# Compression layers of a hybrid decoder layer in two column strips, with six weight slots in the front and a later split of tile 0's rows

## The chip, the cores and the metric

The kernel runs on one core of one Trainium2 chip. The metric is the time of one execution on the device in microseconds (us). Five engines run beside each other: TensorE (PE; its weight loads are told apart as PEld), VectorE (DVE), ScalarE (ACT), GpSimd (POOL) and SyncE (SP), which here issues the plain DMAs. Each engine takes its instructions in the written order, and they meet at semaphores.

## What is computed

One decoder layer over 512 tokens of width 1024, then a retrieval of experts:

```python
xn = rms_norm(h, ln1[l])
proj = xn @ w_in[l]
c_h, c_b, c_c, q, kc, vc, ksl, vsl, kwn, vwn, g = jnp.split(proj, SPLIT_POINTS, axis=-1)
conv_out = c_b * short_conv(c_c * c_h, conv_w[l])
kc_c = compress_blocks(r(kc), cmp_pos_k[l], cmp_k_w1[l], cmp_k_w2[l])
vc_c = compress_blocks(r(vc), cmp_pos_v[l], cmp_v_w1[l], cmp_v_w2[l])
attn_out = nsa(q, kc_c, vc_c, r(ksl), r(vsl), r(kwn), r(vwn), gates)
mix = jnp.concatenate([rms_norm(conv_out, gn_conv[l]), rms_norm(attn_out, gn_attn[l])], axis=-1)
h = h + mix @ w_out[l]
h = h + peer(rms_norm(h, ln2[l]), peer_wq[l], peer_subkeys[l], peer_u[l], peer_v[l])
return rms_norm(h, ln_f)

def compress_blocks(k, pos, w1, w2):      # 31 blocks of 32 tokens, 2 groups of 64 channels
    flat = ...                            # (31, 2, 2048)
    return jax.nn.gelu(flat @ w1) @ w2    # w1 (2048, 256), w2 (256, 64)
```

`peer` takes, for each token and each of 8 heads, the best 16 of 128 keys on two sides and the best 16 of their 256 sums, and for the 128 experts so found a row of `u` and a row of `v`, each 1024 wide: 512 x 128 x 8 KB, 537 MB, gathered from HBM.

## The kernel before, in words

**The front** runs once for all four tiles of 128 tokens. `x` is normed and turned; then TensorE multiplies it with 22 weight pieces of 512 KB (`channels`, `tokens`), each cut by ScalarE (`split_hi`, L866) and VectorE (`split_lo`, L1447) into two fp32r parts, into a ring of three pairs `w_parts`. The pieces come through the tensor `stream` with four slots; SP's helper `piece` (L740) loads piece n into slot n % 4 and waits for what releases piece n - 4: the `split_lo` of a split piece, or TensorE's `stream_used` of a piece that it reads itself. `STREAM1` is their order: four key and value pieces, four of q, two of v, then h0, c0, b0 of the convolution, the eight pieces of the compression's first layers (`w1k0..3`, `w1v0..3`), and the nine other convolution pieces.

On TensorE the order is: the projections (L1099, L1110), the gates `gt` (L1133), the hidden layer of the keys, `hidden(0)` (L1148), the turn of the gates (L1080), the hidden layer of the values, `hidden(1)`, then the convolution's first channels `conv(0)`, `conv(1)`, the turn of the hidden rows (L1172), `conv(2)`, the second layers (L1180, L1187), and from there tile 0's attention heads between the convolution's other nine products. A hidden layer is 16 products of a 128 x 62 stationary operand (`kvb`) with a 128 x 256 moving one (a quarter of a w1 piece), in fp32, which the trace shows as two matmul records each. Both write partitions 0 to 61 of a PSUM bank. VectorE and ScalarE then make the gelu (`hx`, `ht`, L1494 to L1505, L901).

**The plan.** From tile 0's attention on, each engine follows a list of gaps (`first_plan`, `put(gap, engine, step)`); inside a gap an engine's steps run in the order in which they were put. `x2_hi` (three ScalarE copies, L1002 to L1004) and `x2_lo` (two VectorE subtractions, L1729 and L1730) lay tile 0's normed rows out in `xcat`, from which TensorE spreads a token's row over the partitions (`spread_x`, L1364). `pq`, `pq_out`, `ps` and `ps_out` make the key scores of a head (L1314, L850, L1328, L850); `keys`, `cand`, `place` and `gates` are VectorE's top-k of a head; `q_turn` (L1275, L1277) and `q_out` (L1635) turn two heads' indices, on which the first gathers of POOL wait (`idx_ready`, L836). `START` = 22 is the last gap before the gathers.

**The gathers** then run for 512 groups of 128 rows, beside the dot products (L1754), the sums of the values (L1345: four 32-column strips of `acc`, each fed by a slot of its own) and the next tiles' front work.

Of the kernel before, what the change touches and what calls it, by code (L numbers as in the profile page):

```python
# [58 lines left out]
SELS = 3  # L59
SLOTS = 4  # L60
# [53 lines left out]


def wq_plan():


    holds = {slot: None for slot in range(WQ_SLOTS)}
    filled = {slot: sum(n % SLOTS == slot for n in range(N1)) if slot < SLOTS else 0 for slot in range(WQ_SLOTS)}  # L120
    oldest = list(range(SLOTS, WQ_SLOTS)) + [n % SLOTS for n in range(N1 - SLOTS, N1)]
    replaces = {n % SLOTS: ("phase1", n) for n in range(N1 - SLOTS, N1)}
# [52 lines left out]
def first_plan():  # L175
# [261 lines left out]
def wide_order():  # L437

    names = ["kc", "vc", "ks", "kw", "q0", "q1", "q2", "q3", "va", "vb", "gt", "hidk", "hidv", "kcc", "vcc"]
    for gap in AHEAD + [gap for tile in INSIDE for gap in tile]:  # L440
# [22 lines left out]
def turn_order():  # L463

    names = ["gt", "hid"]
    for gap in AHEAD:
# [12 lines left out]
def layer(nc, A, out):  # L479
    WIDE, TURN, wq = wide_order(), turn_order(), wq_plan()  # L480
    with ExitStack() as ctx:
# [80 lines left out]
        def probsT_of(t):  # L562
# [56 lines left out]
        w2v = flat[:, 7680:7808].rearrange("p (h n) -> p h n", h=2)  # L619
        hx = flat[:, 4112:4624].rearrange("p (a h) -> p a h", a=2)  # L620
        ht = flat[:, 4624:5136].rearrange("p (a h) -> p a h", a=2)
        hidk = flat[:, 15616:15744].rearrange("p (h g n) -> p h g n", h=2, g=GROUPS)
# [12 lines left out]
        w_out_in = [sem(f"w_out_in{i}") for i in range(2)]  # L635
        streamed = [sem(f"streamed{i}") for i in range(WQ_SLOTS)]
        stream_used = sem("stream_used")
# [89 lines left out]
        def _(sp):  # L727
# [5 lines left out]
            def piece(n, src):  # L733

                before = n - SLOTS
                if before in SPLIT:
                    sp.wait_ge(w_lo, SPLIT.index(before) + 1)
                elif before >= 0:
                    sp.wait_ge(stream_used, before + 1 - sum(m < before for m in SPLIT))
                sp.dma_start(stream[:, n % SLOTS, :], src).then_inc(streamed[n % SLOTS], 16)  # L740

            for n in range(SLOTS):
                piece(n, A["wpack"][n])
# [4 lines left out]
            sp.dma_start(lnf[:], A["lnf"].to_broadcast([P, D])).then_inc(params, 16)  # L748
            for n in range(SLOTS, 9):
                piece(n, A["wpack"][n])  # L750
# [94 lines left out]
        def _(act):  # L845
# [14 lines left out]
            def split_hi(m):  # L860

                n = SPLIT[m]
                act.wait_ge(streamed[n % SLOTS], 16 * (n // SLOTS + 1))
                if m >= NSP:
                    act.wait_ge(w_parts_used, m - NSP + 1)
                nc.scalar.activation(w_parts[m % NSP][0][:], stream[:, n % SLOTS, :], ACT.Copy).then_inc(w_hi, 1)  # L866

# [24 lines left out]
            for k, name in enumerate(("va", "vb")):  # L892
                evac(name, vtok[:, 2 * k:2 * k + 2, :, :].rearrange("p t b c -> p (t b c)"))
                split_hi(11 + k)
            use = WIDE["gt"]
            wait_full(act, wide_full, use)
            nc.scalar.activation(sigT, wide[0:GATES, use % 2, :], ACT.Exp, scale=-1.0).then_inc(wide_free[use % 2], 1)

            def hidden_tanh(a):
                act.wait_ge(hid_poly, a + 1)  # L900
                nc.scalar.activation(ht[0:NBLK, a, :], ht[0:NBLK, a, :], ACT.Tanh, scale=GELU_C).then_inc(hid_tanh, 1)  # L901

# [152 lines left out]
        def _(pe):  # L1055
# [3 lines left out]
            def piece(n):  # L1059

                pe.wait_ge(streamed[n % SLOTS], 16 * (n // SLOTS + 1))
                return stream[:, n % SLOTS, :]

# [74 lines left out]

            def hidden(a):

                name = "kv"[a]
                use = WIDE[f"hid{name}"]
                wait_free(pe, wide_free, use)
                pe.wait_ge(kvb_ready, a + 1)
                for m in range(LPAIRS):
                    if m % 4 == 0:
                        w = piece(STREAM1.index(f"w1{name}{m // 4}")).rearrange("p (m n) -> p m n", m=4)
                    ins = nc.tensor.matmul(wide[0:NBLK, use % 2, 0:256], kvb[:, a, m, :], w[:, m % 4, :],  # L1148
                                           start=(m == 0), stop=(m == LPAIRS - 1))
                    let_go(ins)  # L1150
                    held[0] = stream_used if m % 4 == 3 else None
# [14 lines left out]
            pe.wait_ge(hid_out, 2)  # L1166
            use = TURN["hid"]
            wait_free(pe, turn_free, use)
            for a in range(2):
                for hh in range(2):  # L1170
                    o = (2 * a + hh) * NBLK
                    ins = nc.tensor.transpose(turn[:, use % 2, o:o + NBLK], hx[0:NBLK, a, hh * P:(hh + 1) * P],  # L1172
                                              ident[0:NBLK, 0:NBLK])
            ins.then_inc(turn_full[use % 2], 1)
            conv(2)
            wait_read(pe, turn_free, use)
            use = WIDE["kcc"]
# [208 lines left out]
        def _(dve):  # L1386
# [56 lines left out]
            def split_lo(m):  # L1443

                n = SPLIT[m]
                dve.wait_ge(w_hi, m + 1)
                v.tensor_tensor(w_parts[m % NSP][1][:], stream[:, n % SLOTS, :], w_parts[m % NSP][0][:],  # L1447
                                ALU.subtract).then_inc(w_lo, 1)
# [37 lines left out]
            wait_read(dve, turn_free, use)  # L1486
            then(v.reciprocal(sg, sg))

            def hidden(a):

                use = WIDE["hid" + "kv"[a]]
                wait_full(dve, wide_full, use)
                hxa, hta = (z[0:NBLK, a, :] for z in (hx, ht))
                v.tensor_copy(hxa, wide[0:NBLK, use % 2, 0:256]).then_inc(wide_free[use % 2], 1)  # L1494
                wait_read(dve, wide_free, use)
                then(v.tensor_tensor(hta, hxa, hxa, ALU.mult))
                then(v.tensor_scalar(hta, hta, 0.044715, 1.0, ALU.mult, ALU.add))
                v.tensor_tensor(hta, hta, hxa, ALU.mult).then_inc(hid_poly, 1)

            hidden(0)  # L1500
            hidden(1)
            for a in range(2):
                hxa, hta = (z[0:NBLK, a, :] for z in (hx, ht))
# [3 lines left out]
            use = TURN["hid"]  # L1507
            wait_full(dve, turn_full, use)
            for a in range(2):
                for hh in range(2):  # L1510
                    o = (2 * a + hh) * NBLK
                    src = turn[:, use % 2, o:o + NBLK].rearrange("p (g n) -> p g n", g=GROUPS)
# [3 lines left out]
            ins.then_inc(turn_free[use % 2], 1)  # L1516

# [358 lines left out]
```

## Time and profile before

| what | us |
|---|---|
| median of three runs (lowest, highest) | 1615.84 (1613.91, 1622.33) |
| the profiled execution | 1621.66 |
| its span, first to last instruction | 1619.9 |
| PE busy | 1232.8 (76%) |
| DVE busy | 1164.7 (72%) |
| ACT busy | 381.1 (24%) |
| POOL busy | 491.4 (30%) |
| mean granted TensorE clock, of full speed | 0.834 |

The profile's page gives shares over the whole span. The front and the gathers have different limits, so the chain of waits is to be read by stage; the timeline then shows the single instructions, in us from the start of the span, with the idle time before an instruction and what ended it in brackets. Where several records of a kind follow each other, a row merges them (x32).

### The profile page before, as it was taken

What the parts mean: (1) busy time and instruction counts of PE and PEld (TensorE: products, weight loads), DVE (VectorE), ACT (ScalarE), POOL (GpSimd) and SP (SyncE); (2) the same over time, 40 slices, a digit from 0 to 9 for tenths busy, and PEclk for the clock granted to TensorE, in tenths of its full rate; (3) what the DMA queues carried; (4) which work ended last, traced back from release to release, by engine and by line L of the source; (5) the groups of instructions that cost most, each with busy time, mean ns of one, the idle gap of its engine ahead of it and who ended that gap; (6) DMA issues with size and microseconds to landing.
All of it is one profiled execution on the core that took longest, in us unless ns stands there. A gap on an engine that the chain in (4) does not pass through costs nothing.

```text
span 1619.9 us, 18903 instructions
## 1 busy us (share of the span) xinstructions
PE 1232.8 (76%) x6076; PEld 661.4 (41%) x6076; DVE 1164.7 (72%) x3213; ACT 381.1 (24%) x1115; POOL 491.4 (30%) x539
## 2 busy tenths in 40 slices
PE   5999967877777678788776787887777767777664
PEld 5867653444334234444343343444333323332221
DVE  5235687776887787877977778788877777777555
ACT  4213221122312122222122132233121211111110
POOL 1000012332333323333333333333333333333331
PEclk9999987987888788888798778899787776777777
DMA  6342269997999999999999999999999999999995
GB/s 246 99 144 104 104 215 399 396 379 313 420 412 424 423 423 409 401 412 365 421 416 423 423 421 382 380 424 409 415 424 424 423 423 423 423 423 417 416 423 230
DMA packets 89296, 593.48 MB, mean 366 GB/s; under 512 B 10480, under 2 KB 11120, under 8 KB 23280
## 3 DMA queue, kind: packets, MB, share of 16 engines
q0 software_dynamic: 73728, 536.90, 80.3%
q1 hardware_dynamic: 15472, 55.38, 9.3%
q8 instruction: 50, 0.82, 0.2%
q14 instruction: 46, 0.38, 0.1%
HBM read 589.10 MB, written 2.10 MB: 365 GB/s over the span
## 4 chain that ended last, share of the span: by engine, by line
PE 38%; DVE 25%; DMA 23%; issue 10%; POOL 2%; ACT 2%; SPq 0%; POOLq 0%; DVEq 0%; ACTq 0%
DMA ring<-uv_dram,idxq 17%; PE acc L1345 7%; DVE ring L1754 7%; PE wide L1314 6%; DMA w_out_sb<-uv_dram,idxq 5%; PE att_ps L1364 4%; PE acc L1099 4%; PE turn L1364 4%; PE wide L1099 3%; PE wide L1294 3%; POOL ring L836 2%; PE wide L1213 2%; PE wide L1080 1%; DVE w_out_sb L1754 1%; DVE si L1586 1%
## 5 line engine op out<-in xcount | busy, mean ns | idle before, releaser
L836 POOL DMA_INDIRECT ring<-uv_dram,idxq x416 | 391.8, 942 | 755.0 <-PE acc L1345 611.8
L1364 PE MATMUL turn<-xcat,sel 128*128 128x512 f32 x512 | 226.6, 530 | 242.0 <-DVE ph L1754 226.6
L1345 PE MATMUL acc<-ring 128*32 128x512 f32 x1664 | 320.6, 763 | 15.7 <-DVE ring L1772 15.7
L1754 DVE CUSTOM_DVE_ANT_0 ring<-ring,att_ps 128x1024 f32<-128x1024 f32 x208 | 253.4, 1218 | 98.0 <-DMA ring<-uv_dram,idxq 69.5
L1754 DVE CUSTOM_DVE_ANT_0 ring<-ring,turn 128x1024 f32<-128x1024 f32 x208 | 253.2, 1217 | 67.5 <-DMA ring<-uv_dram,idxq 41.1
L1364 PE MATMUL att_ps<-xcat,sel 128*128 128x512 f32 x512 | 232.7, 543 | 75.5 <-DVE ph L1754 74.8
L1364 PEld LDWEIGHTS turn<-xcat,sel 128*128 128x128 f32 x512 | 93.3, 227 | 419.3 <-DVE ph L1754 371.7
L1035 ACT ACTIVATE sel<-block_cols,one_row 128x128 fp32r<-128x128 f32 x512 | 194.5, 394 | 292.8 <-PE turn L1364 225.6
L1364 PEld LDWEIGHTS att_ps<-xcat,sel 128*128 128x128 f32 x512 | 99.6, 238 | 170.4 <-DVE ph L1754 143.3
L836 POOL DMA_INDIRECT w_out_sb<-uv_dram,idxq x96 | 91.1, 948 | 171.9 <-PE acc L1345 142.8
L1345 PEld LDWEIGHTS acc<-ring 128*32 128x32 f32 x1664 | 62.1, 131 | 154.0 <-issue 104.3
L1345 PE MATMUL acc<-w_out_sb,ring 128*32 128x512 f32 x384 | 115.0, 730 | 2.6 <-DVE ring L1772 2.4
L1314 PEld LDWEIGHTS wide<-convT,stream 128*128 128x128 f32 x768 | 100.9, 205 | 4.5
L1314 PE MATMUL wide<-convT,stream 128*128 128x128 f32 x768 | 101.4, 289 | 0.0
L1772 DVE SCALAR_TENSOR_TENSOR ring<-pt,pg 128x16 f32<-128x16 f32 x128 | 24.2, 189 | 84.2 <-issue 51.5
L1754 DVE CUSTOM_DVE_ANT_0 w_out_sb<-w_out_sb,att_ps 128x1024 f32<-128x1024 f32 x48 | 58.5, 1219 | 22.5 <-DMA w_out_sb<-uv_dram,idxq 16.1
L1050 ACT ACTIVATE pt<-pt 128x4 f32<-128x4 f32 x128 | 25.8, 201 | 197.4 <-DVE pt L1764 197.4
L1754 DVE CUSTOM_DVE_ANT_0 w_out_sb<-w_out_sb,turn 128x1024 f32<-128x1024 f32 x48 | 58.5, 1218 | 14.9 <-DMA w_out_sb<-uv_dram,idxq 8.4
L1447 DVE TENSOR_TENSOR w_lo<-stream,w_hi 128x1024 fp32r<-128x1024 f32 x22 | 26.8, 1222 | 45.3 <-ACT w_hi L866 45.3
L1199 PE MATMUL wide<-kT,qT 64*128 64x128 f32 (+3 forms) x128 | 50.9, 544 | 0.0
L951 ACT ACTIVATE probs<-wide,nmax 128x128 f32<-128x128 f32 (+2 forms) x48 | 26.2, 546 | 100.8 <-DVE nmax L1569 100.2
L1314 PE MATMUL wide<-probs,stream 128*128 128x128 f32 x256 | 35.1, 303 | 10.4 <-ACT convT L951 9.5
(254 smaller groups left out, 1602.0 us busy)
## 6 DMA issues: line engine op xcount, KB each, us to landing
stream<-wq_dram SPq DMA_DIRECT2D x52, 512.0 KB, 8.3
stream<-wpack_dram SPq DMA_DIRECT2D x30, 512.0 KB, 4.2
ring<-uv_dram,idxq POOLq DMA_INDIRECT x416, 12.4
w_out_sb<-w_out_dram SPq DMA_DIRECT2D x2, 2048.0 KB, 7.6
xh<-x_dram SPq DMA_DIRECT2D x4, 512.0 KB, 6.6
out_dram<-xn SPq DMA_DIRECT2D x4, 512.0 KB, 11.7
w_out_sb<-uv_dram,idxq POOLq DMA_INDIRECT x96, 12.1
subk<-subk_dram SPq DMA_DIRECT2D x1, 1024.0 KB, 9.0
```

What stands on the lines that cost most here:

```text
L836: nc.gpsimd.indirect_dma_start(out=slot(n, slice(0, 2 * D)), out_offset=None, in_=A["uv"], in_offset=bass.IndirectOffsetOnAxis(ap=idxq[:, ...
L951: nc.scalar.activation(probs_of(t)[:, n % 2, 0:keys], wide[:, use % 2, 0:keys], ACT.Exp, bias=nmax[:, n:n + 1], accum_out=sums[:, b, h:h + ...
L1035: nc.scalar.activation(sel[:, n % SELS, :], block_cols[:, :, :].rearrange("p b k -> p (b k)"), ACT.Copy, scale=one_row[:, j % 2, i:i + 1]) ...
L1099: ins = nc.tensor.matmul(banks[:, use % 2, :], w[a][:, c, :], xn[b][:, c, :], start=(c == 0 and (a, b) == parts[0]), stop=(c == DC - 1 and ...
L1199: nc.tensor.matmul(wide[:, use % 2, 0:(t + 1) * P], qT[rows, j, t * P:(t + 1) * P], kT[rows, b, 0:(t + 1) * P], start=True, stop=True).the ...
L1213: ins = nc.tensor.matmul(to, probsT_of(t)[:, n % 2, kb * P:(kb + 1) * P], vtok[:, kb, b, (h // HPG) * HD:(h // HPG + 1) * HD], start=(kb = ...
L1294: ins = nc.tensor.matmul(wide[:, use % 2, :], lhs, w_out[:, c + CC * (name == "ya"), i * 512:(i + 1) * 512], start=(c == 0), stop=(c == CC ...
L1314: ins = nc.tensor.matmul(wide[:, use % 2, a * P:(a + 1) * P], w[:, c, :], xT2s[t > 0][:, c * P:(c + 1) * P], start=(c == 0 and p == 0), st ...
L1345: ins = nc.tensor.matmul(acc[32 * j:32 * j + 32, half, :], zbuf[:, at:at + 32], slot(n, slice(D + half * 512, D + (half + 1) * 512)), star ...
L1364: ins = nc.tensor.matmul(xb[n % 2][:, half, :], sel[:, n % SELS, :], xcat[:, j // 2, half * 512:(half + 1) * 512], start=True, stop=True)
L1447: v.tensor_tensor(w_parts[m % NSP][1][:], stream[:, n % SLOTS, :], w_parts[m % NSP][0][:], ALU.subtract).then_inc(w_lo, 1)
L1754: v.tensor_tensor_reduce(u, u, xb[n % 2][:, :, :].rearrange("p a d -> p (a d)"), 1.0, 0.0, ALU.mult, ALU.add, ph[:, group % 2, j:j + 1]).t ...
```

## The change

- `STREAM1` keeps h0 ahead of the w1 pieces, interleaves the eight (`w1k0, w1v0, w1k1, ...`), and puts c0 and b0 behind them.
- The first 19 pieces go through six slots: the four of `stream`, and the tensors `probs` and `probsT`, unused until tile 0's attention but for `x`'s squares and the fourth turned `x` tile; so pieces 4 and 5 wait for `x_squared` and `x_turned`. From piece 19 on there are four slots.
- `hidden()` makes both hidden layers at once: for each of 16 steps a product for the keys into partitions 0 to 61 and one for the values into partitions 64 to 125 of one bank. The gates' turn comes before it. `hx` and `ht` hold keys and values on these two partition ranges, and the turn of the hidden rows takes two banks.
- The splits of c0 and b0 move behind the gates' exponential on ScalarE and behind the gates' reciprocal on VectorE, and there they stand ahead of the gelu.
- `x2_hi` moves from gap 18 to gap 20, and `x2_lo` from gap 18 to the head of gap 22 (`START`), behind the top-k of the first two heads and ahead of `q_out`.

```diff
+EARLY, EARLY_SLOTS = 19, 6
 STREAM1 = (["kc", "vc", "ks", "kw", "q0", "q1", "q2", "q3", "v0", "v1"]
-           + ["h0", "c0", "b0"] + [f"w1k{i}" for i in range(4)] + [f"w1v{i}" for i in range(4)]
+           + ["h0"] + [f"w1{a}{i}" for i in range(4) for a in "kv"] + ["c0", "b0"]
            + [f"{s}{c}" for c in range(1, CC) for s in "hcb"])
...
+def piece_slot(n):
+    return n % EARLY_SLOTS if n < EARLY else (n - EARLY + 1) % WQ_SLOTS
+def piece_before(n):
+    return max((m for m in range(n) if piece_slot(m) == piece_slot(n)), default=-1)
+def piece_fills(n):
+    return sum(piece_slot(m) == piece_slot(n) for m in range(n + 1))
...
-    put(18, "act", "x2_hi")
-    put(18, "dve", "x2_lo")
+    put(20, "act", "x2_hi")
+    put(START, "dve", "x2_lo")
...
+        pieces = ([stream[:, k, :] for k in range(WQ_SLOTS)]
+                  + [z[:, :, :].rearrange("p a b -> p (a b)") for z in (probs, probsT)])
...
+        hid_rows = slice(0, NBLK), slice(64, 64 + NBLK)
...
             def piece(n, src):
-                before = n - SLOTS
+                before = piece_before(n)
+                if n == WQ_SLOTS:
+                    sp.wait_ge(x_squared, TILES)
+                elif n == WQ_SLOTS + 1:
+                    sp.wait_ge(x_turned, 2 * TILES)
...
             for k, name in enumerate(("va", "vb")):
                 evac(name, vtok[:, 2 * k:2 * k + 2, :, :].rearrange("p t b c -> p (t b c)"))
-                split_hi(11 + k)
             use = WIDE["gt"]
             wait_full(act, wide_full, use)
             nc.scalar.activation(sigT, wide[0:GATES, use % 2, :], ACT.Exp, scale=-1.0).then_inc(wide_free[use % 2], 1)
+            split_hi(CONV0 + 1)
+            split_hi(CONV0 + 2)
...
-            def hidden(a):
+            def hidden():
+                use = WIDE["hid"]
                 wait_free(pe, wide_free, use)
-                pe.wait_ge(kvb_ready, a + 1)
+                pe.wait_ge(kvb_ready, 2)
                 for m in range(LPAIRS):
+                    for a in range(2):
+                        w = pieces[piece_slot(STREAM1.index(f"w1{'kv'[a]}{m // 4}"))].rearrange("p (m n) -> p m n", m=4)
+                        if m % 4 == 0:
+                            piece(STREAM1.index(f"w1{'kv'[a]}{m // 4}"))
+                        ins = nc.tensor.matmul(wide[hid_rows[a], use % 2, 0:256], kvb[:, a, m, :], w[:, m % 4, :],
+                                               start=(m == 0), stop=(m == LPAIRS - 1), skip_group_check=True)
+                        let_go(ins)
+                        if m % 4 == 3 and a == 0:
+                            ins.then_inc(stream_used, 1)
+                        held[0] = stream_used if m % 4 == 3 and a else None
                 ins.then_inc(wide_full[use % 2], 1)
-            hidden(0)
             wait_read(pe, wide_free, WIDE["gt"])
             transposes("gt", [sigT[:, t * P:(t + 1) * P] for t in range(TILES)], GATES)
-            hidden(1)
+            hidden()
...
-            for m in range(8, CONV0 + NSP):
+            for m in range(8, CONV0 + 1):
                 split_lo(m)
...
             then(v.reciprocal(sg, sg))
-            hidden(0)
-            hidden(1)
+            split_lo(CONV0 + 1)
+            split_lo(CONV0 + 2)
+            use = WIDE["hid"]
+            wait_full(dve, wide_full, use)
+            for a in range(2):
+                ins = v.tensor_copy(hx[hid_rows[a], :], wide[hid_rows[a], use % 2, 0:256])
...
```

## Rows read from the trace of the kernel before

**Rows 1.** The page, its second part: busy DMA engines, tenths, 40 equal slices

```profile
DMA  6342269997999999999999999999999999999995
```

**Rows 2.** Chain that ended last, in order: start us, us, what, records merged

```profile
78.85 5.54 PE wide L1133 x24
84.40 7.05 PE wide L1148 x32
91.44 0.35 PE turn L1080 x4
91.80 0.59 PE wide L1148 x2
92.41 5.42 DMA stream<-wpack_dram
97.87 1.94 PE wide L1148 x8
99.81 11.29 PE acc L1099 x48
```

**Rows 3.** Stretches: length, busy PE, PEld, DVE, ACT, POOL; PEclk; DMA share; GB/s

```profile
125.00:155.00 30.00, 29.94 (x156) 24.00 (x155) 15.04 (x34) 12.13 (x34) 1.29 (x1) 1.00 0.35 136
155.00:183.00 28.00, 27.16 (x136) 21.70 (x134) 16.21 (x35) 10.09 (x31) 1.81 (x2) 1.00 0.05 11
```

**Rows 4.** Timelines of PE and PEld, 293 to 296 us: one group of four-strip products

```profile
293.42 1.93 PE L1345 MATMUL acc<-ring 128*32 128x512 f32 x16
...
293.42 0.16 PEld L1345 LDWEIGHTS acc<-ring 128*32 128x32 f32 x8 [0.35 <-issue]
293.87 0.13 PEld L1345 LDWEIGHTS acc<-ring 128*32 128x32 f32 x4 [0.30 <-issue]
```

**Rows 5.** Timelines of ACT, DVE and PE about the hidden layers

```profile
84.43 0.59 ACT L897 ACTIVATE atmp<-wide 24x512 f32<-24x512 f32 x1 [2.76 <-PE wide L1133]
...
97.87 1.94 PE L1148 MATMUL wide<-stream,ring 128*62 128x256 f32 x8 [0.74 <-DMA stream<-wpack_dram]
...
101.97 0.42 DVE L1505 SCALAR_TENSOR_TENSOR ring<-ring 62x256 f32<-62x256 f32 x1 [0.15 <-ACT ring L901]
...
111.03 0.46 PE L1172 MATMUL turn<-ident,ring 62*128 62x62 f32 x4
```

**Rows 6.** Weight pieces' DMAs, issued 84:88, 23:30, 88:92, 92:96: KB, us to landing

```profile
stream<-wpack_dram SPq DMA_DIRECT2D x1, 512.0 KB, 3.4
...
stream<-wpack_dram SPq DMA_DIRECT2D x2, 512.0 KB, 3.9
...
stream<-wpack_dram SPq DMA_DIRECT2D x2, 512.0 KB, 4.5
...
stream<-wpack_dram SPq DMA_DIRECT2D x3, 512.0 KB, 4.8
```

**Rows 7.** Timeline of all engines, 206 to 232 us

```profile
206.88 0.71 PE L1328 MATMUL wide<-subk,probsT 128*128 128x128 f32 x4 [0.47 <-ACT probsT L850]
...
208.87 1.05 ACT L1004 ACTIVATE xcat<-xn 64x1024 fp32r<-64x1024 f32 x1
209.95 0.47 ACT L850 ACTIVATE keys_s<-wide,rstd 128x256 f32<-128x256 f32 x1
210.03 1.22 DVE L1729 TENSOR_TENSOR xcat<-xn,xcat 64x1024 fp32r<-64x1024 f32 x1 [4.81 <-ACT xcat L1004]
...
212.54 0.49 DVE L1582 MAX8 sv<-keys_s 128x8 f32<-128x128 f32 x2
...
228.14 1.22 PE L1328 MATMUL wide<-subk,probsT 128*128 128x128 f32 x4 [2.69 <-ACT probsT L850]
...
230.18 0.23 DVE L1628 TENSOR_SCALAR gatep<-bexp,brec 128x16 f32<-128x16 f32 x1
...
231.06 0.19 DVE L1635 CAST idxq<-wide 128x32 uint32<-128x32 f32 x1 [0.64 <-PE wide L1277]
```

**Rows 8.** Instructions of line 1148: ns of one, least/median/most; first and last start us

```profile
L1148 PEld LDWEIGHTS wide<-stream,ring x64: 131/135/135, 84.3 to 99.2; 128*62 128x62 f32 x64
L1148 PE MATMUL wide<-stream,ring x64: 379/379/429, 84.3 to 99.4; 128*62 128x256 f32 x64
```

More of the change, by code:

```diff
@@ L113, in fills @@
     return count
+def piece_slot(n):
[4 more added lines that the diff above has]
+    return sum(piece_slot(m) == piece_slot(n) for m in range(n + 1))
 def wq_plan():
     holds = {slot: None for slot in range(WQ_SLOTS)}
[L120 to L122 removed]
+    filled = {slot: sum(piece_slot(n) == slot for n in range(N1)) for slot in range(WQ_SLOTS)}
+    oldest = [piece_slot(n) for n in range(N1 - WQ_SLOTS, N1)]
+    replaces = {piece_slot(n): ("phase1", n) for n in range(N1 - WQ_SLOTS, N1)}
     plan = {}
@@ L437, in wide_order @@
 def wide_order():
-    names = ["kc", "vc", "ks", "kw", "q0", "q1", "q2", "q3", "va", "vb", "gt", "hidk", "hidv", "kcc", "vcc"]
+    names = ["kc", "vc", "ks", "kw", "q0", "q1", "q2", "q3", "va", "vb", "gt", "hid", "kcc", "vcc"]
     for gap in AHEAD + [gap for tile in INSIDE for gap in tile]:
@@ L463, in turn_order @@
 def turn_order():
-    names = ["gt", "hid"]
+    names = ["gt", "hidk", "hidv"]
     for gap in AHEAD:
@@ L635, in layer @@
         w_out_in = [sem(f"w_out_in{i}") for i in range(2)]
-        streamed = [sem(f"streamed{i}") for i in range(WQ_SLOTS)]
+        streamed = [sem(f"streamed{i}") for i in range(EARLY_SLOTS)]
         stream_used = sem("stream_used")
@@ L739, in piece @@
                     sp.wait_ge(stream_used, before + 1 - sum(m < before for m in SPLIT))
-                sp.dma_start(stream[:, n % SLOTS, :], src).then_inc(streamed[n % SLOTS], 16)
-            for n in range(SLOTS):
+                sp.dma_start(pieces[piece_slot(n)], src).then_inc(streamed[piece_slot(n)], 16)
+            for n in range(WQ_SLOTS):
                 piece(n, A["wpack"][n])
@@ L748, in _ @@
             sp.dma_start(lnf[:], A["lnf"].to_broadcast([P, D])).then_inc(params, 16)
-            for n in range(SLOTS, 9):
+            for n in range(WQ_SLOTS, 9):
                 piece(n, A["wpack"][n])
@@ L862, in split_hi @@
                 n = SPLIT[m]
-                act.wait_ge(streamed[n % SLOTS], 16 * (n // SLOTS + 1))
+                act.wait_ge(streamed[piece_slot(n)], 16 * piece_fills(n))
                 if m >= NSP:
                     act.wait_ge(w_parts_used, m - NSP + 1)
-                nc.scalar.activation(w_parts[m % NSP][0][:], stream[:, n % SLOTS, :], ACT.Copy).then_inc(w_hi, 1)
+                nc.scalar.activation(w_parts[m % NSP][0][:], pieces[piece_slot(n)], ACT.Copy).then_inc(w_hi, 1)
             split_hi(0)
@@ L1059, in piece @@
             def piece(n):
-                pe.wait_ge(streamed[n % SLOTS], 16 * (n // SLOTS + 1))
-                return stream[:, n % SLOTS, :]
+                pe.wait_ge(streamed[piece_slot(n)], 16 * piece_fills(n))
+                return pieces[piece_slot(n)]
             def let_go(ins):
@@ L1166, in _ @@
             pe.wait_ge(hid_out, 2)
-            use = TURN["hid"]
-            wait_free(pe, turn_free, use)
             for a in range(2):
+                use = TURN["hid" + "kv"[a]]
+                wait_free(pe, turn_free, use)
                 for hh in range(2):
[L1171 to L1174, printed above, removed]
+                    ins = nc.tensor.transpose(turn[:, use % 2, hh * NBLK:(hh + 1) * NBLK],
+                                              hx[hid_rows[a], hh * P:(hh + 1) * P], ident[hid_rows[a], hid_rows[a]])
+                ins.then_inc(turn_full[use % 2], 1)
             conv(2)
-            wait_read(pe, turn_free, use)
+            wait_read(pe, turn_free, TURN["hidk"])
+            wait_read(pe, turn_free, TURN["hidv"])
             use = WIDE["kcc"]
@@ L1446, in split_lo @@
                 dve.wait_ge(w_hi, m + 1)
-                v.tensor_tensor(w_parts[m % NSP][1][:], stream[:, n % SLOTS, :], w_parts[m % NSP][0][:],
+                v.tensor_tensor(w_parts[m % NSP][1][:], pieces[piece_slot(n)], w_parts[m % NSP][0][:],
                                 ALU.subtract).then_inc(w_lo, 1)
@@ L1487, in _ @@
             then(v.reciprocal(sg, sg))
[L1489 to L1495, printed above, removed]
+            split_lo(CONV0 + 1)
[4 more added lines that the diff above has]
+                ins = v.tensor_copy(hx[hid_rows[a], :], wide[hid_rows[a], use % 2, 0:256])
+            ins.then_inc(wide_free[use % 2], 1)
+            wait_read(dve, wide_free, use)
+            for a in range(2):
+                hxa, hta = (z[hid_rows[a], :] for z in (hx, ht))
                 then(v.tensor_tensor(hta, hxa, hxa, ALU.mult))
@@ L1498, in hidden @@
                 v.tensor_tensor(hta, hta, hxa, ALU.mult).then_inc(hid_poly, 1)
-            hidden(0)
-            hidden(1)
             for a in range(2):
-                hxa, hta = (z[0:NBLK, a, :] for z in (hx, ht))
+                hxa, hta = (z[hid_rows[a], :] for z in (hx, ht))
                 dve.wait_ge(hid_tanh, a + 1)
                 v.scalar_tensor_tensor(hxa, hta, 1.0, hxa, ALU.add, ALU.mult).then_inc(hid_out, 1)
-            use = TURN["hid"]
-            wait_full(dve, turn_full, use)
             for a in range(2):
+                use = TURN["hid" + "kv"[a]]
+                wait_full(dve, turn_full, use)
                 for hh in range(2):
-                    o = (2 * a + hh) * NBLK
-                    src = turn[:, use % 2, o:o + NBLK].rearrange("p (g n) -> p g n", g=GROUPS)
+                    src = turn[:, use % 2, hh * NBLK:(hh + 1) * NBLK].rearrange("p (g n) -> p g n", g=GROUPS)
                     for dst in ([hidk[:, hh, :, 0:NCMP]] if a == 0 else
```

18 lines of the change are left out of this document (5 added, 13 removed).

## Prediction

> **What bounds the kernel now.** I read three views. The page's second part first: the DMA engines are about nine tenths busy from the seventh slice on, almost to the end [rows 1]. That is the gather stage, and the change touches nothing in it. What the change can move is the moment at which the first gather is issued; what follows waits on semaphores that all hang on that start, so I take every microsecond won ahead of it as a microsecond at the end. The chain of waits comes next, cut to the front: from 78.85 to 111 us it is TensorE almost alone, with one DMA wait in it [rows 2]. The stretches behind show TensorE busy for 29.94 of 30 us and 27.16 of 28 us, at a granted clock of 1.00, the 2.4 GHz level [rows 3], so a shift of TensorE at 99.8 us is still there at 183 us. Last the timeline about 206 to 231 us: there TensorE no longer leads, but VectorE, first waiting for ScalarE's three copies, then through the top-k of two heads; its rows stand with step 2.
>
> **Step 1, the hidden layers.** Today they and the gates' turn reach from 84.40 to 99.81 us: 15.41 us [rows 2]. One layer takes 7.05 us for 16 steps, 0.44 us a step, two records of 0.22 us; the second repeats it, and a DMA adds the gap before 97.87.
>
> Do two strips run side by side? The four-strip products are the nearest row: 16 records, each 512 columns wide, in 1.93 us [rows 4]. By the hidden layer's pace (256 columns in 0.22 us) one record of 512 columns takes 0.44 us, so 16 in a row would take 7 us; four waves of four take 1.76 us, and the waves do follow 0.45 us apart. So I take two records a wave, and 0.44 us for a step of both layers. From the other side the bound is 0.88 us a step, no overlap at all.
>
> Then the new order in time:
> - The gates' turn now stands directly behind the gates' products, so TensorE waits for ScalarE's exponential, which starts at 84.43 and takes 0.59 us [rows 5]. Before, `hidden(0)` hid it. The turn takes 0.35 us [rows 2]: the hidden layers start at about 85.45.
> - Twelve steps end at 85.45 + 12 x 0.44 = 90.7. The last quarter needs `w1k3` and `w1v3`. They are pieces 17 and 18, in the slots of `w1k0` and `w1v0` (11 and 12), so they are issued only when the first quarter has been used: four steps and a matmul's tail, 87.4, and a step later 87.85. (Pieces 11 to 16 were let in by splits that ended long before.)
> - A piece lands 3.4 us after issue if it is alone, 3.9 to 4.8 us with others in flight [rows 6], and 5.42 us in the case that stood in the chain [rows 2]. Pieces 19 and 20 follow closely, so I take 4.6: 92.45, a stall of 1.7 us. The ends are 91.25 and 93.25.
> - Four more steps: 94.2 (93.0 to 95.0).
>
> Gain of step 1: 99.81 - 94.2 = 5.6 us, between 4.8 and 6.8.
>
> What I cost at nothing. *Splits of c0 and b0*: their slots are those of `w1k1` and `w1v1`, free at about 89.2 and 89.6; with 4.8 to 5.4 us for the DMA, ScalarE's copy (1.05 us, as each copy of rows 7) and VectorE's subtraction (1.22 us, same size) c0 is ready at about 97 and b0 at 98. `conv(0)` on h0, 5.65 us (half of 11.29), runs until 99.85 and `conv(1)` until 105.5, so both have room; gone, each late microsecond costs one. *The gelu* is queued behind these splits on both engines: two copies, two polynomials and a product from 98 on end at about 102, and TensorE needs them at 105.5. Before, they ended at 102.4 and were turned at 111.03 [rows 5]; the cover shrinks from 8.6 to about 3.5 us. *SP's two new waits* hold pieces 4 and 5 and all behind them (6 to 8, the copies of keys and values, pieces 9 on), but end with the turn of `x`, before TensorE's first projection; piece 4 is the fifth that TensorE uses, over 20 us later at 5.6 us each.
>
> **Step 2, tile 0's rows.** Before, `ps` of head 0 was full at 206.88 + 0.71 = 207.6, but ScalarE's `ps_out` stood behind the three copies and ran at 209.95, and VectorE's `x2_lo` waited 4.81 us for these copies and held the top-k until 212.54 [rows 7]. Now `ps_out` follows at once (0.47 us) and the top-k starts at 208.1: 4.4 us earlier. It lasts as long as before, so `gates` of the second head, which ended at 230.41, ends at 226.0. But `x2_lo` is put ahead of `q_out` in gap 22, so its 2.48 us (210.03 to 212.51) are paid there: 228.5. In return `q_turn`, for which VectorE waited 0.64 us, now lies beside it. `q_out`: about 228.6 instead of 231.06. ScalarE's 3.2 us of copies lie between `best_exp` of head 0 and `ps_out` of head 2, which nobody needs before gap 22; `best_exp` itself now has little slack, for which I take off 0.1. Gain 2.4 us; 1.8 if `q_turn` is late, 2.5 at best. TensorE's first spread waits for `x2_lo` too, but also for ScalarE's masks behind the third head's `best_exp`, which come later.
>
> **Sum.** 5.6 + 2.4 = 8.0 us, between 6.6 and 9.3. The profiled execution took 1621.66 us (span 1619.9): 1613.7 in its own terms. It lies 5.8 us above the median of 1615.84, and the front has no part in such spread that I can see; against the median the forecast is **1607.8 us**.
>
> **Rivals.**
> - *The weights are the new wait.* A stall of 2.5 us (landing at 93.25), and then a lower clock: behind 2.69 us without work four records took 1.22 us instead of 0.71 [rows 7]. That may cost 2 us more: gain about 3 + 2.4, 1610.5 us. Against it: 0.74 us without work at 97 us did nothing to the pace [rows 5]. Chance 0.12.
> - *Loads in the open.* Each wave pays one weight load, 0.135 us [rows 8]: 32 x (0.135 + 0.22) = 11.4 us, end 96.9, gain 2.9 + 2.4, 1610.5 us. Against it: the next wave's loads of the four strips were issued within the running wave [rows 4]. Chance 0.05. The Trainium skill (TensorE: Matmul & The Clock Gate, Part 3) says that a weight load overlaps running products only where the row groups differ, which those of two column strips don't; by that rule this rival would be the forecast, and rows 4, with four strips over all rows, speak against it.
> - *No overlap.* The strips take turns: 32 steps of 0.44 us end at 99.5, gain 0.3 + 2.4, 1613.1 us. Rows 4 speak against it, though for strips of 32 columns, not 64. Chance 0.08.
> - *Slower.* Alternating strips lose both overlap and prefetch: each of 64 records takes load and stream, 0.135 + 0.379 us [rows 8], 32.9 us, end 118.4; 18.5 lost and 2.4 won, 1632 us. It would decide from 0.52 us a wave on (15.41 - 1.05 + 2.4 us over 32 waves). Chance 0.04.
>
> **How the numbers follow.** The forecast has the rest, 0.71. Half a per cent, 8.1 us, is about what a measurement can tell from no change, and the forecast lies on this edge. Half of its chance lies beyond it, with a little from the others: faster 0.40, same 0.55, slower 0.05. The three runs before spread over 8 us, so a median may move by some 3 us on top of 1606.5 to 1609.2; with the two cases at 1610.5 and most of that at 1613.1 the range is 1603.5 to 1613.5.
>
> **What would show it.** The hidden layers as 64 records from about 85.5 on, first 24 waves 0.22 us apart, a stall named DMA before the last eight, `conv(0)` at 94.2; no wait of TensorE for splits or gelu until 183 us less 5.6; the first top-k behind `ps_out` without x2 copies ahead, and `q_out` 8.0 us earlier at 223.0; the span behind the first gather unchanged. Wrong would be a `conv(0)` after 95.0, a wait for `w_lo` ahead of `conv(1)`, or a gather stage that ends at the same time in spite of its earlier start.

## The result and the profile after

| | before | after |
|---|---|---|
| median of 20 runs each, same chip (lowest, highest), us | 1618.88 (1613.41, 1623.67) | 1613.87 (1609.82, 1620.69) |
| ratio after / before, 95% interval | | 0.9974 (0.9962 to 0.9986) |
| the profiled execution, us | 1621.66 | 1618.06 |
| its span, us | 1619.9 | 1616.3 |
| `conv(0)` starts, us | 99.74 | 94.21 |
| first `pq` starts, us (takes) | 202.60 (3.81) | 196.91 (5.44) |
| first gather issued, us | 231.53 | 225.08 |
| from there to the end of the span, us | 1388.4 | 1391.2 |

The change made the kernel 4.2 us faster by the ratio (2.3 to 6.2), 5.0 us by the medians; 8.0 were forecast. The time of 1613.87 us lies above the range that ended at 1613.5. The ratio is within half a per cent of no change, for which the chance was 0.55.

Read in the order of the prediction. The page, its second part (busy tenths of the DMA engines in 40 slices): the gather stage is as full as before [rows 1].

```profile
DMA  7342279997999999999999999999999999999995
```

The chain that ended last, cut to the front of the kernel after (start, us, what, records merged), stands against [rows 2]:

```profile
78.70 5.56 PE wide L1158 x24
...
84.28 0.60 ACT atmp L919
...
84.92 0.42 PE turn L1105 x4
85.34 2.31 PE wide L1175 x19
...
87.67 4.62 DMA stream<-wpack_dram
...
92.34 1.94 PE wide L1175 x14
94.28 11.30 PE acc L1124 x48
105.58 0.27 PE turn L1199 x4
```

The gates' turn (L1105) now waits for ScalarE's exponential, the hidden layers (L1175) start at 85.3, and the DMA of `w1v3`, issued at 87.67 when the first quarter was used, lands 4.62 us later and ends the stall. `conv(0)` (L1124) starts at 94.2. The timeline of TensorE shows the two strips running (a row is one or more records; `probsT` holds `w1k0`, `stream` holds `w1v0`, later the last quarters):

```profile
85.27 0.43 PE L1175 MATMUL wide<-probsT,ring 128*62 128x256 f32 x1
85.28 0.43 PE L1175 MATMUL wide<-stream,ring 128*62 128x256 f32 x1
85.54 0.38 PE L1175 MATMUL wide<-probsT,ring 128*62 128x256 f32 x1
85.54 0.38 PE L1175 MATMUL wide<-stream,ring 128*62 128x256 f32 x1
85.75 0.38 PE L1175 MATMUL wide<-probsT,ring 128*62 128x256 f32 x1
...
90.89 0.65 PE L1175 MATMUL wide<-probsT,ring 128*62 128x256 f32 x2 [0.22 <-DMA probsT<-wpack_dram]
92.34 0.43 PE L1175 MATMUL wide<-stream,ring 128*62 128x256 f32 x1 [0.80 <-DMA stream<-wpack_dram]
```

A record of the keys and one of the values start together, and the next pair follows 0.21 to 0.22 us behind (0.26 to 0.27 behind the start and behind the stall): two layers in the time of one. Durations of the single instruction are as before [rows 8]; the loads, 135 ns each, lie wholly beside the products:

```profile
L1175 PEld LDWEIGHTS wide<-stream,ring x40: 131/135/136, 85.3 to 93.7; 128*62 128x62 f32 x40
L1175 PE MATMUL wide<-stream,ring x40: 378/380/428, 85.3 to 93.9; 128*62 128x256 f32 x40
```

The timelines of ScalarE, VectorE and TensorE about them answer to [rows 5]:

```profile
94.71 1.06 ACT L889 ACTIVATE w_hi<-stream 128x1024 fp32r<-128x1024 f32 x1 [9.84 <-DMA stream<-wpack_dram]
95.95 1.06 ACT L889 ACTIVATE w_hi<-stream 128x1024 fp32r<-128x1024 f32 x1 [0.18 <-DMA stream<-wpack_dram]
...
95.87 2.40 DVE L1475 TENSOR_TENSOR w_lo<-stream,w_hi 128x1024 fp32r<-128x1024 f32 x2 [9.44 <-ACT w_hi L889]
...
101.53 0.87 DVE L1533 SCALAR_TENSOR_TENSOR ring<-ring 62x256 f32<-62x256 f32 x2
```

The splits of c0 and b0 are done at 98.3 and the gelu behind them at 102.4; the turn that needs it is at 105.58. Both are covered, as costed. The stretches behind, moved by 5.6 us, are as dense as [rows 3]:

```profile
119.40:149.40 30.00, 29.94 (x155) 24.08 (x155) 15.06 (x35) 12.11 (x34) 1.29 (x1) 1.00 0.36 137
149.40:177.40 28.00, 27.07 (x136) 21.64 (x134) 16.24 (x34) 10.08 (x31) 1.91 (x2) 1.00 0.05 10
```

And the timeline of all engines from the first `pq` to the first gather stands against [rows 7]:

```profile
196.91 5.44 PE L1342 MATMUL wide<-probs,stream 128*128 128x128 f32 x32 [0.88 <-ACT probs L1012]
...
202.82 0.71 PE L1356 MATMUL wide<-subk,probsT 128*128 128x128 f32 x4 [0.47 <-ACT probsT L873]
...
203.63 0.47 ACT L873 ACTIVATE keys_s<-wide,rstd 128x256 f32<-128x256 f32 x1 [0.86 <-PE wide L1356]
...
204.21 0.49 DVE L1609 MAX8 sv<-keys_s 128x8 f32<-128x128 f32 x2 [4.68 <-ACT keys_s L873]
...
222.10 1.22 DVE L1756 TENSOR_TENSOR xcat<-xn,xcat 64x1024 fp32r<-64x1024 f32 x1
...
224.60 0.19 DVE L1662 CAST idxq<-wide 128x32 uint32<-128x32 f32 x1
...
225.08 1.12 POOL L859 DMA_INDIRECT ring<-uv_dram,idxq  x1 [47.04 <-DVE idxq L1662]
```

The key scores go to the top-k at once, `x2_lo` (222.10, the second half at 223.34) stands ahead of `q_out` (224.60), and TensorE's index turn lies beside it. From the first `pq_out` to `q_out` it is 22.21 us (202.39 to 224.60) where it was 24.61 (206.45 to 231.06): 2.40 us won, the number forecast.

Two things don't fit. The first `pq`, the query product of the first head, takes 5.44 us instead of 3.81. And only 3.6 us of the 6.45 us that the first gather starts earlier are left at the end of this span.

### The profile page after: what moved, and what is told of

Its sections match the earlier page's. It is cut to its first block, busy times and chain, and to the rows that moved or that the text cites. A ratio compares the mean times of both kernels' runs of the same rounds, so it can differ in the third digit from the quotient of the medians.

```text
span 1616.3 us, 18902 instructions
## 1 busy us (share of the span) xinstructions
PE 1223.0 (76%) x6076; PEld 657.4 (41%) x6076; DVE 1165.4 (72%) x3213; ACT 380.6 (24%) x1115; POOL 490.7 (30%) x539
## 4 chain that ended last, share of the span: by engine, by line
PE 39%; DVE 24%; DMA 23%; issue 10%; POOL 2%; ACT 2%; SPq 0%; POOLq 0%; DVEq 0%; ACTq 0%
DMA ring<-uv_dram,idxq 18%; PE acc L1373 8%; DVE ring L1781 7%; PE wide L1342 6%; PE att_ps L1392 4%; PE turn L1392 4%; PE acc L1124 4%; DMA w_out_sb<-uv_dram,idxq 4%; PE wide L1322 3%; PE wide L1124 3%; POOL ring L859 2%; PE wide L1241 2%; PE wide L1105 1%; DVE w_out_sb L1781 1%; DVE bi L1613 1%
## 5 line engine op out<-in xcount | busy, mean ns | idle before, releaser
L1373 PE MATMUL acc<-w_out_sb,ring 128*32 128x512 f32 x384 | 111.7, 711 | 3.0 <-DVE ring L1799 3.0
L1475 DVE TENSOR_TENSOR w_lo<-stream,w_hi 128x1024 fp32r<-128x1024 f32 x19 | 23.1, 1222 | 31.7 <-ACT w_hi L889 31.6
```

What stands on the lines that cost most here:

```text
L1373: ins = nc.tensor.matmul(acc[32 * j:32 * j + 32, half, :], zbuf[:, at:at + 32], slot(n, slice(D + half * 512, D + (half + 1) * 512)), star ...
```

## Experiments

All times are medians of 6 to 12 runs, taken in five rounds; ratios stand against the kernel before on the same chip, with 95% intervals. What the trace of each shows is set in one table behind them. First each half of the change alone, a pure delay, and two more slots.

**The hidden layers alone** (the kernel after, with `x2` where it was):

```diff
-    put(20, "act", "x2_hi")
-    put(START, "dve", "x2_lo")
+    put(18, "act", "x2_hi")
+    put(18, "dve", "x2_lo")
```

> Step 1 alone: the two strips and the six slots, with x2_hi and x2_lo where they were. Front: conv(0) at 94.3 us as in the changed kernel; the first gather at 231.5 - 5.4 = 226.1 us if the first pq takes 3.8 us as before, 227.7 us if it takes 5.4 us as in the changed kernel's trace. Rigid theory (what is won ahead of the first gather is won at the end): 5.4 or 3.8 us faster than before, ratio 0.9967 to 0.9976. Theory that step 1 lengthens the gather stage (its slots and banks change there) by the 2.9 us seen in the traces: 1 to 2.5 us faster. Theory that the stage's length wanders by some 3 us whatever is changed: the stage behind the first gather lies anywhere between 1385 and 1392 us in this one trace.

Measured: 0.9971 (0.9957 to 0.9986), 1616.24 against 1620.02 us, or 4.7 us less by the ratio. `conv(0)` starts at 94.33, as in the kernel after; the first `pq`, at 196.98, takes 3.81 us.

**`x2` alone** (the reverse edit, on the kernel before):

```diff
-    put(18, "act", "x2_hi")
-    put(18, "dve", "x2_lo")
+    put(20, "act", "x2_hi")
+    put(START, "dve", "x2_lo")
```

> Step 2 alone on the kernel before: x2_hi in gap 20, x2_lo at the head of gap 22. Front: conv(0) at 99.8 us, q_out of the first pair 24.6 - 2.4 = 22.2 us behind the first pq_out, first gather at 229.1 us. Rigid theory: 2.4 us faster, ratio 0.9985. Theory that step 2 lengthens the gather stage by 2.9 us: 0.5 us slower, ratio 1.0003.

Measured: 0.9979 (0.9966 to 0.9993), 1616.40 against 1620.02 us. Its front is that of the kernel before up to here, yet `conv(0)` starts at 98.52, not 99.74. By the ratio it is 3.4 us faster (1.1 to 5.5), so this half doesn't lengthen the gathers by the 2.9 us that one expectation took. With the 4.7 us of the hidden layers the two halves make 8.1.

**The kernel before, with its front held up**: five products of VectorE between its scaling of `x` and the reciprocal root of `x`'s norm, whose output nobody reads.

```diff
             dve.wait_ge(xw_ready, TILES)
+            for _ in range(5):
+                then(v.tensor_tensor(xn2[:], xh[:, 0, :], ln1, ALU.mult))
```

> The kernel before with a pure delay: five more VectorE products of 128 x 1024 into a tensor not yet used (5 x 1.25 us), ahead of the rsqrt of x's norm, on the chain that ended last. First gather at 231.5 + 6.2 = 237.7 us. Rigid theory: 6.2 us slower, ratio 1.0038. Theory that the gather stage takes up part of a shift, as it seems to take up 2.9 of 6.45 us in the two traces: 3.4 us slower, ratio 1.0021.

Measured: 1.0033 (1.0017 to 1.0049), 1625.27 against 1620.02 us. Its first gather, at 236.10, is 6.0 us later than that of the kernel before taken again (230.10, below); the time is 5.3 us longer (2.8 to 7.9). That agrees with the rigid shift that the prediction took, but the interval also takes in the 3.4 us of the other expectation. The kernel after with the same delay (below) adds to it: 6.5 us longer than the kernel after without it, 1619.16 against 1612.67 us on one chip.

**Eight slots** for the first 21 pieces, so that no last quarter waits for a first one:

```diff
-EARLY, EARLY_SLOTS = 19, 6
+EARLY, EARLY_SLOTS = 21, 8
...
                   + [z[:, :, :].rearrange("p a b -> p (a b)") for z in (probs, probsT)]
+                  + [xn2[:, :], convT[:, 2:4, :].rearrange("p a s -> p (a s)")])
```

> The changed kernel with eight slots in the front instead of six, for the first 21 pieces: xn2 and the upper half of convT, both unused until tile 0's attention is done, take two more pieces. Then none of the eight w1 pieces waits for another one's use, and c0 and b0 follow when w1k0 and w1v0 have been used. The DMA waits of 0.2 and 0.8 us in the hidden layers go, and conv(0) starts at 92.6 instead of 94.3 us. First gather at 223.4 us, or 221.8 if the first pq also takes 3.8 us. Rigid theory: 1.7 us faster than the changed kernel, 6 us faster than before (ratio 0.996) if the 2.9 us in the gather stage stay lost, 8.1 us (0.995) if they don't.

Measured: 0.9933 (0.9913 to 0.9954), 1609.19 against 1620.02 us: 10.9 us less by the ratio (7.5 to 14.1), which takes in the 8.1 of the expectation but not the 6. Its chain of waits in the front (columns as above):

```profile
84.65 0.43 PE turn L1106 x4
85.08 7.06 PE wide L1176 x64
92.14 11.29 PE acc L1125 x48
```

All 64 records run through in 7.06 us, what one layer alone took [rows 2]; the DMA is gone from the chain. From the end of the gates' products to `conv(0)` it is 8.15 us (83.99 to 92.14), where the kernel after has 10.02 (78.70 + 5.56 to 94.28): the stall there is the slots' doing, and costs 1.9 us. The four traces with eight slots all have 8.14 or 8.15 us for this stretch, the six with six slots 9.76 to 10.38, so the stall is worth 1.6 to 2.2 us.

Then both kernels again unaltered, to see how far one profiled execution speaks for a kernel, and `q_out` put first.

**The kernel after again**:

> The changed kernel once more, unaltered, on one chip with the kernel before. In the first five traces the front's gain differed by what the two weight waits and the first pq's clock did in that execution: the kernel before waited about 1 us for the last piece of the hidden layers in its trace, and not at all in two other traces of the same front; the changed kernel's first pq took 5.4 us in its trace and 3.8 us in the four others. Rigid theory with usual executions: the hidden layers win 4.4 us and the later split 2.4, so 6.8 us, ratio 0.9958, less about 1.6 us times the share of executions with the slow pq. Theory that the two steps together lose something that neither loses alone: 3.7 to 4.2 us again, ratio 0.9974 to 0.9977.

Measured: 0.9948 (0.9932 to 0.9964), 1610.89 against 1619.55 us: 8.4 us less, in spite of a first `pq` of 5.43 us in its trace. A loss of the two halves together, 0.9974 again, is not seen.

**The kernel before again**:

> The kernel before against itself: ratio 1.000, with the interval that the wandering of single executions leaves (about 0.0015 each way). Its trace is a second look at the same front: if the DMA wait in the hidden layers was a matter of that one execution, conv(0) starts near 98.6 us instead of 99.74; if it is the rule, near 99.7. The stage behind the first gather was 1385.2 to 1392.3 us in six traces; any value in that range speaks for wandering, one outside against it.

Measured: 0.9997 (0.9980 to 1.0014). Its chain of waits over the hidden layers, against [rows 2]:

```profile
83.89 7.05 PE wide L1148 x32
90.94 0.35 PE turn L1080 x4
91.30 7.09 PE wide L1148 x32
98.38 11.29 PE acc L1099 x48
```

There is no DMA in it: the hidden layers and the turn take 14.49 us (83.89 to 98.38), not 15.41. The half with `x2` alone shows 14.45 on the same front and the held-up one 14.45. The wait of [rows 2], a landing of 5.42 us, belonged to one execution of four. All four issue this last piece, `w1v3`, at the same place, 0.6 us behind the start of `hidden(1)`, as its slot comes free there; TensorE needs it some 4.7 us later. In the other three it landed after 4.5, 3.5 and 4.2 us, so only the first was late.

**`q_out` ahead of `x2_lo`** (the kernel after, `x2_lo` put behind the steps of the top-k and `q_out` in the last gap):

```diff
-    put(START, "dve", "x2_lo")
...
+    put(START, "dve", "x2_lo")
```

> The changed kernel with x2_lo put behind q_out in gap 22 instead of ahead of it. q_out then waits for q_turn (0.65 us behind gates) instead of x2_lo (2.5 us): the first gather 1.8 us earlier than in the changed kernel. But VectorE reaches the first dot product no earlier, since x2_lo is then done behind q_out. Theory that the gathers' start counts: 1.8 us faster than the changed kernel (ratio about 0.9947 to 0.9965 against before). Theory that the first dots count: no difference to the changed kernel. From the trace: first dot against first gather, 8.9 us apart before (240.4 against 231.5), 10.7 then; the third and fourth dot waited for their rows by about 1.2 us each before, so part of the 1.8 us should show there.

Measured: 0.9959 (0.9945 to 0.9974), 1612.71 against 1619.55 us; the kernel after, on the same chip, 1610.89. The first gather is issued at 221.57, 1.35 us earlier than in the quickest trace of the kernel after (222.92), but the first dot product, which needs `x2_lo` too, starts at 233.0 against 231.81 in that trace. No gain is seen (1.8 us more by the medians, the intervals overlap), so the place ahead of `q_out` shows no cost.

**Both**, eight slots and `q_out` first:

> Eight slots and x2_lo behind q_out together. Eight slots alone measured 0.9933 (0.9913 to 0.9954) against before, with the first gather at 221.3 us. First gather at 219.5 us. If the gathers' start counts: 1.8 us faster than eight slots alone, ratio about 0.992; if the first dots count: the same as eight slots alone.

Measured: 0.9946 (0.9926 to 0.9966), 1610.77 against 1619.55 us. The first `pq` takes 5.44 us here, for the first time with eight slots.

Last, whether that slow `pq` comes with the moment at which the front arrives, or with the work ahead of it.

**The kernel after once more**:

> The changed kernel a third time, unaltered. The two comparisons so far gave 0.9974 (0.9962 to 0.9986) and 0.9948 (0.9932 to 0.9964). From the fronts of the traces: the kernel before without the DMA wait issues its first gather at 230.1 us, the changed one at 225.1 to 225.7 with the slow first pq and 223.5 to 224 without; if the rest wanders alike in both, the gain is 5 to 6.5 us, ratio 0.996 to 0.997. Theory that the changed kernel loses more in the gather stage: 0.9974 or above again. Theory that the full forecast holds: 0.995.

Measured: 0.9938 (0.9920 to 0.9956), 1612.67 against 1621.84 us: 10.1 us less by the ratio (7.1 to 13.0). Of the three expectations only the full forecast, 0.995, lies in this interval. The first `pq` takes 3.81 us, without any edit.

**The kernel after, with its front held up** by the same five products:

> The changed kernel with the pure delay of the earlier run (five VectorE products ahead of the rsqrt of x's norm; there conv(0) came 6.05 us later). First gather at 231.1 us with the slow first pq, 229.5 without, against 230.1 in the kernel before. If the gather stage is the same in both kernels: as fast as before within 1 us, ratio 0.9994 to 1.0006. If the change makes the stage longer by 2.9 us: ratio 1.0012 to 1.0024.

Measured: 0.9985 (0.9971 to 0.9999), 1619.16 against 1621.84 us. Its first gather is at 231.69, where the kernel before has it (231.53 and 230.10), and the time is no longer than before's: no sign that the change takes something back behind the first gather. It is even 2.4 us shorter (0.2 to 4.7), which neither expectation allowed and nothing here explains. The `pq` takes 5.36 us at another moment, 203.60.

**Eight slots, with TensorE kept at work** ahead of the first `pq`, by a few products into a free bank that add nothing to the result:

```diff
                     if t == 0:
+                        wait_read(pe, conv_free, 3 * CC - 1)
+                        for _ in range(2 - i):
+                            nc.tensor.matmul(acc[:, 1, 0:256], ident[:], qT[:, 0, 0:256], start=True, stop=True)
```

> Eight slots, and three more fp32 products of 128 x 128 by 128 x 256 on TensorE into a bank not in use, in the gaps about the second turn of x2, where TensorE otherwise waits 1.07 and 0.88 us ahead of the first pq. They add nothing to the result. Theory that the slow first pq (three of ten traces: the granted clock at 0.50 in it) follows from these gaps: it takes 3.8 us here, as in the eight-slot trace; first gather at 221.3 us and a time like eight slots alone (ratio 0.9933) or up to 0.5 us better in the middle. Theory that the clock falls there whatever TensorE does in the gaps: 5.4 us in some executions, this trace may show either. If the products come late they delay the turn: pq(0) later than 194.8 us.

Measured: 0.9938 (0.9915 to 0.9962), 1611.12 against 1621.84 us; `pq` 3.81 us, at 195.19. Eight slots without them had 3.81 us too, so this run can't tell whether the products keep the clock up.

**Eight slots again**:

> The eight-slot kernel again, unaltered, beside the changed kernel on the same chip. First gather at 221.1 to 222.9 us, against 225.1 to 225.7 in the changed kernel. Rigid theory: 2 to 4 us faster than the changed kernel, 8 to 9 us faster than before, ratio 0.9945 to 0.995 (first measurement 0.9933, 0.9913 to 0.9954).

Measured: 0.9933 (0.9910 to 0.9956), 1611.83 against 1621.84 us.

The places in the traces, from the timelines; "stage" is the span less the first gather's issue:

| kernel | `conv(0)` | first `pq` (takes) | first gather | stage | profiled, over its median |
|---|---|---|---|---|---|
| before | 99.74 | 202.60 (3.81) | 231.53 | 1388.4 | +2.8 |
| before again | 98.31 | 201.18 (3.81) | 230.10 | 1390.5 | +2.4 |
| `x2` alone | 98.52 | 201.38 (3.81) | 227.92 | 1385.2 | -1.6 |
| before, held up | 104.36 | 207.19 (3.81) | 236.10 | 1392.3 | +4.9 |
| hidden layers alone | 94.33 | 196.98 (3.81) | 225.89 | 1390.5 | +1.9 |
| after | 94.21 | 196.91 (5.44) | 225.08 | 1391.2 | +4.2 |
| after again | 94.83 | 197.55 (5.43) | 225.72 | 1392.6 | +9.1 |
| after once more | 93.72 | 196.37 (3.81) | 222.92 | 1393.5 | +5.5 |
| after, held up | 100.92 | 203.60 (5.36) | 231.69 | 1388.7 | +3.0 |
| `q_out` first | 93.91 | 196.59 (3.81) | 221.57 | 1390.2 | +0.8 |
| eight slots | 92.06 | 194.75 (3.81) | 221.28 | 1385.4 | -0.8 |
| eight slots again | 92.19 | 194.91 (3.81) | 221.45 | 1388.8 | +0.1 |
| eight slots, `q_out` first | 91.81 | 194.50 (5.44) | 221.09 | 1390.4 | +2.5 |
| eight slots, kept at work | 92.55 | 195.19 (3.81) | 221.75 | 1387.8 | +0.1 |

The stage goes from 1385.2 to 1393.5 us, whatever the front does. The best measure of this is one kernel against itself: the kernel before taken again issues its first gather 1.43 us ahead of its first trace, and over the 512 gathers this lead goes from -3.9 to +6.2 us. The lead of the kernel after over the kernel before goes from -0.2 to 8.2. So the 3.6 us left at the end of one pair of traces are no measure of what the change lost.

One look into it: the 71st gather of the kernel before, and of the kernel after (timeline, one row of each):

```profile
427.37 0.94 POOL L836 DMA_INDIRECT ring<-uv_dram,idxq  x1 [6.25 <-PE acc L1345]
```

```profile
424.03 0.94 POOL L859 DMA_INDIRECT ring<-uv_dram,idxq  x1 [9.20 <-PE acc L1373]
```

The 6.45 us of the first gather are 3.34 here; four gathers earlier they were still 6.30 (416.46 and 410.16). The stretches about that place (length, busy PE, PEld, DVE, ACT, POOL; PEclk; DMA share; GB/s), of the kernel before and then after:

```profile
421.00:424.00 3.00, 3.00 (x17) 2.45 (x16) 2.49 (x5) 1.78 (x7) 0.13 (x1) 0.73 1.00 423
424.00:427.00 3.00, 3.00 (x22) 0.92 (x22) 2.65 (x9) 1.92 (x8) 0.00 (x0) 1.00 1.02 431
```

```profile
415.00:418.00 3.00, 3.00 (x15) 2.81 (x13) 2.49 (x5) 1.28 (x4) 0.00 (x0) 0.50 1.02 429
418.00:421.00 3.00, 3.00 (x9) 1.37 (x8) 1.23 (x7) 0.90 (x4) 0.00 (x0) 0.50 1.01 429
```

The second pair lies 6 us earlier because the kernel after does. TensorE is busy all the time in both, but the kernel before has a granted clock of 0.73 and then 1.00 (2.4 GHz) here, the kernel after 0.50 (1.2 GHz), and the gather waits for TensorE (`<-PE acc`) in both. The same four records of one product take 0.70 us in the one and 1.23 in the other:

```profile
423.90 0.70 PE L1199 MATMUL wide<-kT,qT 64*128 64x256 f32 x4
```

```profile
419.02 1.23 PE L1227 MATMUL wide<-kT,qT 64*128 64x256 f32 x4
```

Some 120 gathers later the difference is 6.7 us again. So a place of this stage shifts by some 3 us with the clock that a stretch was granted; what shifts it back is not shown.

## Why the prediction was wrong, and where it was right

**The base, 3.0 of the 6.1 us missed.** The step that failed was "against the median the forecast is 1607.8 us": the sum was laid on a median of three runs, 1615.84 (the first three of the twenty), for which "some 3 us" of movement were allowed. In four sets of 17 to 29 runs the kernel before took 1618.88, 1620.02, 1619.55 and 1621.84 us, always 3.0 to 6.0 more. The profiled execution lay 2.8 us above what the kernel usually takes there, not 5.8. Of the miss, 1613.87 - 1607.8 = 6.1, this is 1618.88 - 1615.84 = 3.0.

**The gain, the other 3.0 us** (8.0 forecast, 5.0 by the medians). The traces show two parts of it, one in step 1's sum, one on the path behind it:

- "The front has no part in such spread that I can see" was wrong, and with it the start of step 1's sum, "99.81 - 94.2 = 5.6 us". The end, 94.2, was met: 94.21, 94.83 and 93.72 in three traces. But the 0.74 us without work in front of the last eight records [rows 5] was taken as a cost of the old order, while in three other traces of the same code there is none: the piece is always issued as late, but it landed in time. From the end of the gates' products to `conv(0)` the old order usually takes 14.45 to 14.49 us and the new one 10.02: 4.5 us, not 5.6 (4.1 to 4.7 over all six traces with six slots).
- "The span behind the first gather unchanged" was right as far as the two held-up kernels can tell, but the path ahead of it was not: the first `pq` was a term left out, and cost 1.6 us more in two of the three traces of the kernel after. The prediction looked for a lower clock behind the DMA stall only, where none came: the hidden layers' waves kept their pace. With both, 4.5 + 2.4 = 6.9 us are left where the `pq` is quick and 5.3 where it is slow.

From a usual first gather at 230.1, the kernel after starts its own 5.0, 4.4 and 7.2 us earlier. Its three ratios, 0.9974, 0.9948 and 0.9938, are 4.2, 8.4 and 10.1 us: two of the three comparisons reach the 8.0 forecast, which the leads in their traces explain only in part. Weighted by the inverse squares of their intervals they give 0.9959, or 6.7 us of 1619, beside the 5.3 to 6.9 of the traces. The first and the third don't overlap: the scatter between comparisons is larger than the interval of one says. So what of the 3.0 us these two parts explain, and what is the scatter of this one comparison, stays open. Whether the stage lengthens by a us or two in the kernel after is left open: its three traces have 1391.2 to 1393.5, but they are of executions that lay 4.2 to 9.1 us above their medians, and the held-up one has 1388.7.

**Right, step by step.** *Two strips run side by side*, waves 0.21 to 0.22 us apart, loads hidden: the rivals of loads in the open, of no overlap and of a loss are out. So is the rival of the weights with its lower clock: the stall was 1.6 to 2.2 us, not 2.5, and the pace behind it did not fall. The Trainium skill (TensorE: Matmul & The Clock Gate, Part 3) lets a weight load overlap only where the row groups differ; the traces here don't agree, with 64 records of two strips over all rows in 7.06 us and loads of 0.135 us that would have added 4.3 over 32 waves. *The weights' stall* was there, from the last quarter's slots: 1.7 us costed, 1.9 measured; `w1v3` landed at 92.30 against 92.45. *The splits and the gelu* were covered. *SP's two new waits* show no cost: the gates' products end at 83.7 to 84.7 us in the nine traces with the new slots and no delay, and at 83.9 to 84.4 in the three of the old order. *Step 2* gave 2.40 us.

**The better version** is the one with eight slots: 0.9933 twice, on two chips, against 0.9974, 0.9948 and 0.9938 of the kernel after. Beside the latter, on one chip, it is 1611.83 against 1612.67, which the intervals don't tell apart; its front is 1.5 us ahead of the quickest of the other (221.45 and 222.92). `q_out` first adds nothing to it.

## What to carry to other kernels

A wait seen in one profiled execution is a cost only if a second one of the same code shows it. Before it goes into a sum, set the time from the issue of the transfer to its use against its landings in several traces: with 4.7 us of cover and landings of 3.5 to 5.4, some executions wait and some don't; with six slots in the new order all six traces waited, with eight none did. A forecast of a few us on a kernel that spreads over ten needs its base from many runs: take the sum as a difference, and the base's own scatter into the range. Two products with few output columns that read the same rows are worth a look as column strips of one bank, with their weights' slots counted first: the stall that this uncovered took 1.9 us beside the 4.5 won.

## What was not expected of the hardware

The same 32 products of the first `pq`, behind the same work and the same wait (0.88 and 0.89 us for ScalarE), ran at two clocks. The stretches of the kernel after, columns as above, the first of them the two us ahead of the products:

```profile
194.90:196.90 2.00, 0.66 (x4) 0.44 (x5) 1.90 (x7) 0.63 (x2) 0.00 (x0) 1.00 0.00 0
```

```profile
198.00:200.00 2.00, 2.00 (x11) 2.00 (x11) 1.38 (x5) 0.00 (x0) 0.00 (x0) 0.50 0.00 0
```

And of the kernel with the hidden layers alone, whose order up to here is the same, with the row of its timeline:

```profile
194.97:196.97 2.00, 0.66 (x4) 0.44 (x5) 1.90 (x7) 0.63 (x2) 0.00 (x0) 1.00 0.00 0
```

```profile
198.00:200.00 2.00, 2.00 (x20) 2.00 (x20) 1.46 (x5) 0.00 (x0) 0.00 (x0) 1.00 0.03 2
```

```profile
196.98 3.81 PE L1342 MATMUL wide<-probs,stream 128*128 128x128 f32 x32 [0.89 <-ACT probs L1012]
```

In the two us before, TensorE was busy for 0.66 us in both, at a granted clock of 1.00. Then it was granted 0.50 (1.2 GHz) in the one, 11 records in 2 us, and 1.00 (2.4 GHz) in the other, 20 records. Four of fourteen traces show the slow one, at 194.50, 196.91, 197.55 and 203.60, and none of the four with the old hidden layers, too few to say that it comes with the change. What decides it is open: the same kernel showed both.

The landing of a 512 KB piece varies as freely: [rows 6] has 3.4 to 4.8 us; `w1v3`, issued at the same place each time, took 5.42, 4.5, 3.5 and 4.2 us in the old order and 4.35 to 4.98 in the six traces of the new one with six slots; c0 and b0 took 5.7 and 6.5 in the kernel after.
